# Attention sweep: sums of squares made by ScalarE's activations in place of a VectorE reduce

**Profiler page.** The page is one execution under the profiler, slowest core; times in us unless marked ns, Lnnn a source line. Parts: engine busy times, 40 slices in busy tenths (PEclk is TensorE's granted clock), DMA queues, the critical chain, the costliest instruction groups (busy, mean ns, idle before and its releaser), DMA issues. The chain is left out here.

```text
span 2861.4 us, 56621 instructions
## 1 busy us (share of the span) xinstructions
PE 2638.2 (92%) x23456; PEld 2266.2 (79%) x23456; DVE 1870.4 (65%) x1898; ACT 1216.7 (43%) x1577; POOL 594.9 (21%) x389
## 2 busy tenths in 40 slices
PE   7899999999799999999957776999999999699998
PEld 6687888888587788888757676898988999578887
DVE  4755553555756554455378887999999999644443
ACT  5333333434233333333311222788888888411110
POOL 1522222222532222222175553000000000000000
PEclk9899999999899999999989999899999999899999
DMA  7335553333334553333255542233223210522221
GB/s 317 132 111 162 169 162 89 98 109 96 133 125 136 173 167 111 105 96 111 74 210 178 178 158 67 104 105 105 83 84 105 105 46 17 208 94 88 88 88 44
DMA packets 235380, 345.73 MB, mean 121 GB/s; under 512 B 10240, under 2 KB 174464, under 8 KB 216192
## 3 DMA queue, kind: packets, MB, share of 16 engines
q1 hardware_dynamic: 234688, 341.70, 36.7%
q10 hardware_dynamic: 448, 0.53, 0.1%
HBM read 220.55 MB, written 121.63 MB: 120 GB/s over the span
## 5 line engine op out<-in xcount | busy, mean ns | idle before, releaser
L592 PE MATMUL b_ps<-hc_hi,w 128*128 128x512 f32 x3584 | 931.9, 396 | 36.7 <-DVE u L735 16.9
L592 PEld LDWEIGHTS b_ps<-hc_hi,w 128*128 128x128 f32 x3584 | 668.2, 190 | 177.1 <-issue 23.7
L592 PE MATMUL b_ps<-hc_lo,w 128*128 128x512 f32 x1792 | 486.3, 394 | 0.0
L735 DVE TENSOR_TENSOR u<-b_ps,u 128x512 f32<-128x512 f32 x320 | 220.0, 688 | 347.9 <-PE b_ps L592 347.3
L592 PEld LDWEIGHTS b_ps<-hc_lo,w 128*128 128x128 f32 x1792 | 340.5, 190 | 73.7
L1485 DVE TENSOR_TENSOR_SCAN run<-akeep,later_row 128x1024 f32<-128x1024 f32 x144 | 320.5, 2266 | 3.1 <-ACT akeep L1454 3.1
L1454 ACT ACTIVATE akeep<-z_ps 128x1024 f32<-128x1024 f32 x272 | 279.5, 1029 | 74.8 <-PE z_ps L1367 74.4
L1485 DVE TENSOR_TENSOR_SCAN run<-akeep,run,later_row 128x1024 f32<-128x1024 f32 x128 | 293.0, 2330 | 9.7 <-ACT akeep L1454 9.5
L1444 ACT ACTIVATE wt<-t_ps 128x1024 f32<-128x1024 f32 x272 | 279.4, 1027 | 25.6 <-PE t_ps L1381 24.1
L391 POOL TENSOR_TENSOR w_sum<-w_raw 128x512 f32<-128x512 f32 x64 | 87.1, 1360 | 921.0 <-PE b_ps L592 521.8
L1397 PE MATMUL o_ps<-wt,ad 128*64 128x128 f32 x4352 | 268.2, 276 | 0.0
(11 more groups left out here) (164 smaller groups left out, 3299.3 us busy)
## 6 DMA issues: line engine op xcount, KB each, us to landing
w_raw<-in_w_in SPq DMA_DIRECT2D x64, 1024.0 KB, 6.1
o<-s_o SPq DMA_DIRECT2D x16, 1024.0 KB, 5.9
h_raw<-in_w_ada SPq DMA_DIRECT2D x8, 1024.0 KB, 7.9
xg<-in_x SPq DMA_DIRECT2D x4, 2048.0 KB, 15.5
s_gq<-u SPq DMA_DIRECT2D x32, 256.0 KB, 4.8
s_gf<-u SPq DMA_DIRECT2D x32, 256.0 KB, 3.8
s_gk<-sg SPq DMA_DIRECT2D x32, 256.0 KB, 4.2
s_qhi<-sg SPq DMA_DIRECT2D x32, 256.0 KB, 4.6
```

What stands on the lines that cost most here:

```text
L592: mm = nc.tensor.matmul(bank[:, :], wt[:, n % 2, j, k * P:(k + 1) * P], ht[:, j, k * 512:(k + 1) * 512], start=(j < 4 and c == 0), stop=(c ...
L735: nc.vector.tensor_tensor(dst, bank[:, :], add, ALU.add).then_inc(sum_ready, 1)
```

**Old kernel.**

| | before |
|---|---|
| median of 3 runs, us | 2861.34 |
| the profiled execution's own time, us | 2863.2 |
| its span, us | 2861.4 |
| PE (TensorE) busy over the span | 2638.2 us, 92% |
| DVE (VectorE) busy over the span | 1870.4 us, 65% |
| ACT (ScalarE) busy over the span | 1216.7 us, 43% |
| 1990 to 2145 us, inside the sweep: PE / DVE / ACT busy | 154.46 / 154.32 / 135.09 of 155 us |
| mean granted TensorE clock | 0.973 |

**Reference program.**

```python
for nb in range(seq // QBLOCK):                       # QBLOCK = 128
    t0, t1 = nb * QBLOCK, (nb + 1) * QBLOCK
    z = jnp.einsum('bhtd,bhsd->bhts', qh[:, :, t0:t1], kh[:, :, :t1]) * scale
    mask = jnp.arange(t1)[None, :] < (t0 + jnp.arange(QBLOCK))[:, None]
    log_keep = jnp.where(mask, jax.nn.log_sigmoid(-z), 0.0)
    rc = lax.cumsum(log_keep, axis=3, reverse=True)
    after = jnp.concatenate([rc[..., 1:], jnp.zeros_like(rc[..., :1])], axis=-1)
    w = jnp.where(mask, jnp.exp(jax.nn.log_sigmoid(z) + after), 0.0)
    outs.append(jnp.einsum('bhts,bhsd->bhtd', w, vh[:, :, :t1]))
...
o_b = rms_norm(o_b, sb_norm_g[layer])                 # per head, over its 64 columns
o_b = o_b * jax.nn.silu(b_g)
```

**Modification.** ScalarE's one activation over 512 columns becomes eight over 64 columns, each with an accumulator that writes its sum of squares to its column of `stats`. VectorE's reduce over `sqr`, and the semaphore by which it freed `sqr`, go; VectorE's gating then waits for the same group's squares, and ScalarE waits for its own previous group.

```diff
@@ scalar
+                nc.scalar.sem_inc(sq_ready, 1)
...
                     if there(n3, last) and group(n3) is not None:
                         act.wait_ge(r_ready, i * 8 + (group(n3) + 2))
-                        act.wait_ge(red_ready, i * 8 + (group(n3) + 1))
-                        nc.scalar.activation(sqr[:, :], r_ps[:, :], ACT.Square).then_inc(sq_ready, 1)
+                        act.wait_ge(sq_ready, i * 8 + (group(n3) + 1))
+                        for x in range(8):
+                            cols = slice(x * SD, (x + 1) * SD)
+                            stat = keep["stats"][:, bass.ds(i * 64 + (GH * TB + 32 * (n3 // NP) + 8 * (group(n3) % 4) + x), 1)]
+                            sq = nc.scalar.activation(sqr[:, cols], r_ps[:, cols], ACT.Square, accum_out=stat)
+                        sq.then_inc(sq_ready, 1)
@@ vector
-                nc.vector.sem_inc(red_ready, 1)
...
-                        dve.wait_ge(sq_ready, i * 8 + (g + 1))
-                        stats = keep["stats"][:, bass.ds(i * 64 + (GH * TB + 32 * (n2 // NP) + 8 * (g % 4)), 8)]
-                        nc.vector.tensor_reduce(stats, sqr[:, :].rearrange("p (m n) -> p m n", n=SD), AX.X, ALU.add).then_inc(red_ready, 1)
+                        dve.wait_ge(sq_ready, i * 8 + (g + 2))
```

More of the change, by code:

```diff
@@ L1248, in stick @@
         sq_ready = m.sem("asq_ready")
-        red_ready = m.sem("ared_ready")
         og_ready = m.sem("aog_ready")
```

**Outcome.** Change in run time: +0.93%.

The kernel after takes 2889.39 us (median of 6 runs, 2885.53 to 2893.28) against 2861.64 us for the kernel before (median of 6 runs, 2859.98 to 2867.52): a ratio of 1.0093, 95% interval 1.0079 to 1.0108. That is 27.75 us, or 0.87 us for each of the 32 groups.

The account below looks back on a forecast made before the run. The prediction took the TensorE-ScalarE ring, not VectorE alone, to bound the sweep. Longer squares ahead of an eviction would cost 59 us by the sigmoid or up to 72 by the transposes; it took 62, giving 2923 us, range 2893 to 2950.

Parts of the forecast that it names:

- the 21 us of reduces: VectorE in the attention sweep: reduces of 659 ns a group, 32 groups, removed; the saving does not shorten the TensorE-ScalarE ring.
- the ring between TensorE and ScalarE: Attention sweep: scores, first sigmoid, eviction, second sigmoid, next scores; takes about as long per step as VectorE's two scans.
- How long eight pairs take: ScalarE's squares ahead of an eviction: activation plus sum read about 0.37 us, eight 3.0, 2.4 us more than before.
- two slacks: Spare time behind the squares' eviction: 0.56 us before the sigmoid, about 0.14 us before the second transposes.
- the looser path: Delay through the sigmoid behind the eviction: less 0.56 us of slack, 1.85 us per group, 59 us over 32.
- the tighter one by the transposes: Delay through the second transposes, which wait for the eviction to empty PSUM: up to 2.2 us a group, 72 us.
- The strongest way to the other side: Rival: ScalarE's idle time soaks up nearly all 77 us, VectorE stays the limit, about 2840 us; faster given 0.06.

**Why the prediction was right and wrong.**

The forecast was 2923 us, slower, within 2893 to 2950 us. Slower was right; 2889.39 us is below the range.

**What VectorE's saving is worth: right.** The prediction said that the 21 us of reduces would not shorten the sweep, though VectorE was busy 154.3 of 155 us. With the reduce taken out alone (one Square as before, the sums left out) the kernel took 2863.66 us beside 2862.49 before (ratio 1.0005, interval 0.9995 to 1.0014), and with the reduce put back behind the eight activations 2888.97 us, as after. Most of the time that VectorE saved turned into waits for sigmoids (7.3 us before, 23.7 with the reduce taken out).

**Where the loss comes from: right.** The main cause of the 27.75 us is that the eight activations with sums stand on ScalarE ahead of an eviction (the copy of TensorE's transposes out of PSUM), inside the ring between TensorE and ScalarE (scores, sigmoid, eviction, sigmoid, the next scores) that paces the sweep, and hold that eviction 1.59 us in place of 0.65; TensorE's second transposes wait for the emptied PSUM tile, and the sigmoid, the next scores and the scans all follow late. In the first 30 of the 32 groups TensorE's matmuls stand idle there for 20.8 us in sum, and before the change not at all. The proof is the same eight activations moved into ScalarE's waits, with nothing taken away: 2864.41 us, a ratio of 1.0007 (0.9998 to 1.0017) to the kernel before.

**How long eight pairs take: wrong, and this is the step that failed.** The prediction priced a pair of activation and sum read at 0.37 us and eight at 3.0 us, 2.4 us more than the one Square. The trace shows a pair every 0.20 us and eight in 1.59 us, 0.94 us more. (The terms that the prediction names, 0.22 - 0.06 + 0.19, make 0.35; the 0.37 holds 0.02 us between pairs that its rows do not show. That slip is small beside the error.) The price came from pairs of 1024 columns in the conditioning stage, where the next activation starts only after the read has ended (21.38 + 0.19 = 21.57 us, next start 21.59 us). But that stage has a wait on the previous pair in front of each activation (`act.wait_ge(sq_ready, 4 * g + b)`, with the same semaphore counted up by the pair before), and the changed sweep has none within its eight. Without a wait, neighbours overlap by about 0.1 us at both seams. With such a wait put between the eight, they came every 0.35 us in the last 8 groups, close to the forecast, and every 0.44 us in the 24 groups before them, and the kernel took 2966.19 us.

The Trainium skill says in "ScalarE: Activation LUTs", section "What ACT_TABLE_LOAD costs", that activations back to back overlap by about 93 ns. The trace agrees, with 0.22 us of activation followed by its sum read after 0.12 and by the next activation after 0.21, an overlap of 0.10 us at either seam; here it holds for the sum read too.

**How the hold turns into time: the right paths, with too much weight on the looser one.** The prediction took the longer hold of the eviction, less a slack, as lost once in each of the 32 groups, and gave two slacks: 0.56 us ahead of the sigmoid and 0.14 us ahead of the second transposes. It took 62 us, near the 59 of the looser path by the sigmoid, while the tighter one by the transposes gave 72. With the measured hold, the looser path gives (0.94 - 0.56) x 32 = 12 us and the tighter (0.94 - 0.14) x 32 = 26 us, against 27.75 measured. The tighter path decides: in all 31 groups that have an eviction behind their squares, the matmuls of the second transposes now start 0.10 us after its end. The agreement to 2 us is in part luck. The 0.14 us is one step's, and not all of it is slack, since in the kernel after the weight loads of the transposes still start 0.07 us after an eviction that they wait for. And of the loss 3.2 us lie behind the last sigmoid, part of them by a fall of TensorE's clock. Beside the mis-sized hold this is the smaller point: either path with the right hold lies near or below the measured loss, and both with eight pairs at 3.0 us lie far above it.

**The strongest way to the other side** was that ScalarE's idle time would soak up the added work and give 2840 us. Half of it is true: in the place where they stood the pairs soaked up only some of the waits (the sigmoids' wait fell from 55.9 to 38.7 us, but the evictions' wait rose from 23.5 to 37.7), while spread over the waits they cost next to nothing (2864.41 us). But even then no time came below that of the kernel before, since VectorE was not the limit.

**What to carry to other kernels.**

An engine that is busy 99.6% of a stretch, as VectorE was here, need not be what sets its pace: look whether its buffers come in just as it asks for them, and take away its work alone to see. On an in-order engine inside a ring, ask of each added instruction which later one it delays and how much slack the next consumer has there; the same instructions in a wait of that engine can be free. When a row prices an operation, look at what separates its neighbours in the code: a price taken between waits is not that of the same operation back to back.

**What the hardware showed that was not expected.**

- An activation of 128x64 and the read of its sum, 0.22 and 0.19 us long in the rows, go through ScalarE every 0.20 us when nothing is waited for in between; the summed busy time of eight such pairs (3.7 us by the group means of 237 and 223 ns) is over twice the 1.59 us that they take. The durations of such rows cannot be added.
- A wait of each activation on the one before it raised the pitch of the pairs from 0.20 to 0.35 us in the unrolled part, and to 0.44 us in the loop, where the wait's target is computed from a register.
- In the kernel with those waits TensorE, after 2.43 us without a matmul, ran at a granted clock of 0.50 (1.2 GHz) for about 3 us and was back at 1.00 (2.4 GHz) after that, with weighted sums of 2.95 us in place of 1.97. The length of the pause did not decide it alone: the clock fell so in 17 of the 24 looped groups and stayed at 1.00 in seven, all after pauses of 2.3 to 2.4 us. In the kernel after, where TensorE's matmuls paused 0.5 to 1.0 us in such a step, the granted clock stayed at 1.00 (1990 to 2145 us). The Trainium skill, "TensorE: Matmul & The Clock Gate", section "HAM oscillation — how this bites in real kernels", tells of a matmul kernel whose clock falls in each wait for data. The run agrees in those 17 groups, with a wait for an eviction in the place of one for a transfer.
